# A streaming encoder step: the tail's weights in pairs of tiles, two of its products on rounded and remainder parts

**Profile.** How to read it: one execution, slowest core, us unless ns; L and a number is a source line. 1 busy time by engine, 2 the same in 40 slices (tenths; PEclk the granted TensorE clock), 3 DMA queues, 4 the chain that set the end, 5 groups by cost and what they waited for, 6 DMA issues and landing times. The chain is left out here.

```text
span 1536.2 us, 18489 instructions; the slowest of 8 cores (1513.5 to 1536.2 us)
## 1 busy us (share of the span) xinstructions
PE 1313.8 (86%) x7818; PEld 809.9 (53%) x7818; DVE 575.7 (37%) x1158; ACT 245.6 (16%) x286; POOL 332.7 (22%) x249
## 2 busy tenths in 40 slices
PE   6699889999999898999987989997668667677767
PEld 4388777777778476777753323344214224323411
DVE  2244533222222231322264112437608806824711
ACT  2122322222222121222243000110000000000001
POOL 0143241122223121122101000022223223233320
PEclk9699899999999799999998999999899999989988
DMA  9999666777888777988798999999999999999996
GB/s 292 324 308 311 218 196 207 227 238 228 241 249 242 222 233 240 307 258 262 253 303 266 278 307 307 320 290 337 334 332 343 337 334 334 334 341 332 340 338 210
DMA packets 101834, 436.69 MB, mean 284 GB/s; under 512 B 15742, under 2 KB 16086, under 8 KB 79942
## 3 DMA queue, kind: packets, MB, share of 16 engines
q1 hardware_dynamic: 71128, 260.82, 54.1%
q0 software_dynamic: 23040, 167.78, 32.3%
q10 hardware_dynamic: 7584, 6.91, 1.6%
HBM read 432.13 MB, written 3.34 MB: 283 GB/s over the span
## 5 line engine op out<-in xcount | busy, mean ns | idle before, releaser
L186 POOL TENSOR_TENSOR weight_lo<-weight_raw,weight_hi 128x1024 fp32r<-128x1024 f32 x66 | 159.9, 2423 | 485.0 <-ACT weight_hi L175 485.0
L175 ACT ACTIVATE weight_hi<-weight_raw 128x1024 fp32r<-128x1024 f32 x162 | 171.3, 1059 | 517.8 <-PE psum L334 253.1
L186 DVE TENSOR_TENSOR weight_lo<-weight_raw,weight_hi 128x1024 fp32r<-128x1024 f32 x96 | 120.1, 1257 | 198.3 <-ACT weight_hi L175 198.2
L1317 PE MATMUL psum<-token_hi,pick_tokens 128*128 128x512 f32 x320 | 143.1, 447 | 47.2 <-DVE hidden L1634 47.2
L334 PE MATMUL psum<-xm_hi,weight_hi 128*128 128x264 f32 x800 | 168.2, 292 | 0.0
L1324 PE MATMUL psum<-expert_rows_low,group_weights 128*32 128x512 f32 x320 | 117.6, 703 | 59.2 <-DMA expert_rows_low<-in_expert_v,expert_index 31.6
L334 PE MATMUL psum<-xm_lo,weight_hi 128*128 128x264 f32 x800 | 162.7, 285 | 0.0
L334 PE MATMUL psum<-xm_hi,weight_lo 128*128 128x264 f32 x800 | 162.7, 285 | 0.0
L1324 PE MATMUL psum<-expert_rows_high,group_weights 128*32 128x512 f32 x320 | 114.8, 676 | 27.0 <-DMA expert_rows_high<-in_expert_v,expert_index 27.0
L238 PE MATMUL psum<-weight_raw,const_cond 128*32 128x256 f32 x1536 | 120.0, 413 | 20.1 <-DMA weight_raw<-in_w_ada 20.0
L334 PEld LDWEIGHTS psum<-xm_hi,weight_hi 128*128 128x128 f32 x800 | 124.1, 189 | 20.4 <-issue 18.7
(11 more groups left out here) (240 smaller groups left out, 1508.8 us busy)
## 6 DMA issues: line engine op xcount, KB each, us to landing
weight_raw<-in_w_ada SPq DMA_DIRECT2D x192, 512.0 KB, 7.0
weight_raw<-in_w_wide SPq DMA_DIRECT2D x96, 512.0 KB, 6.8
weight_raw<-in_w_kv SPq DMA_DIRECT2D x48, 512.0 KB, 6.2
weight_raw<-in_w_branch SPq DMA_DIRECT2D x32, 512.0 KB, 11.7
weight_raw<-in_w_out SPq DMA_DIRECT2D x32, 512.0 KB, 6.4
weight_raw<-in_w_peer_query SPq DMA_DIRECT2D x32, 512.0 KB, 6.6
weight_raw<-in_w_kv_first SPq DMA_DIRECT2D x16, 512.0 KB, 8.7
x_features<-in_x_features SPq DMA_DIRECT2D x4, 1056.0 KB, 12.7
```

What stands on the lines that cost most here:

```text
L175: act.activation(self.hi[j % SPLIT][:], self.raw[:, n % RAW], ACT.Copy).then_inc(self.rounded, 1)
L186: eng.tensor_tensor(self.lo[j % SPLIT][:], self.raw[:, n % RAW], self.hi[j % SPLIT][:].bitcast(F32), ALU.subtract).then_inc(self.divided[w ...
L1317: pe.matmul(c.bank(b + q), lhs, x_hi[:, at], start=True, stop=False)
```

**Old kernel.**

- time, median of 3: 1535.25 us
- the profiled execution: its own time / span of its slowest core: 1538.32 / 1536.2 us
- TensorE, VectorE, ScalarE, GpSimd busy: 86%, 37%, 16%, 22% of the span
- DMA, mean over the span: 284 GB/s
- branch products in the tail: 838.2 to 907.4 us
- output products: 908.1 to 964.5 us and to 972 us with the last turn
- query products and what is woven into them: from 972 us
- first gather of expert rows issued: 1007.4 us
- one tail matmul (128x512, float32), median: 592 ns
- 855 to 870 us: DMA share, GB/s: 0.97, 237
- 893 to 908 us: DMA share, GB/s: 0.98, 339
- 944 to 958 us: TensorE busy, DMA share, GB/s: 14.00 of 14.00 us, 0.98, 325

**Task.**

```python
merged = jax.nn.sigmoid(ga) * (ya @ w_branch_fox) + jax.nn.sigmoid(gb) * (yb @ w_branch_band)
x = x + g1 * (merged @ w_out)
xf = _rmsnorm(x, norm_ffn) * (1 + sc2) + sh2
x = x + g2 * _peer(xf, w_query, sub_keys, expert_u, expert_v)   # top-k experts, their rows gathered
```

**Modification.** The tail's weights are laid out in pairs of tiles on the host, 8 KB a row, and one transfer of 1 MB fills two neighbouring ring slots once both are free. A tile that is split frees its slot when its remainder has been subtracted, a whole one when its product is done. The branch and the output tiles are split as in the mix stage, the even ones' remainder by GpSimd and the odd ones' by VectorE; ScalarE also rounds the mixer's output and the turned block, VectorE subtracts. The query tiles stay whole. GpSimd's clearing and the picking matrix come after the last output product. Some buffers move, so that the new ones find room.

```diff
@@ -153,15 +153,21 @@
 
         while self.issued < min(until, len(self.plan)):
             n = self.issued
-            if n >= RAW:
-                before = n - RAW
+            tiles = 2 if n >= self.mix_from else 1
+            for before in range(max(n - RAW, 0), n - RAW + tiles):
                 kind = self.plan[before][0]
                 if kind == "whole":
                     sp.wait_ge(self.whole_used, self.count[before] + 1)
                 else:
                     sp.wait_ge(self.divided[kind], self.cut[before] + 1)
-            sp.dma_start(self.raw[:, n % RAW], self.plan[n][1]).then_inc(self.loaded[n % RAW], 16)
-            self.issued += 1
+            slot = self.raw[:, n % RAW] if tiles == 1 else self.raw[:, n % RAW:n % RAW + 2, :].rearrange("p a n -> p (a n)")
+            sp.dma_start(slot, self.plan[n][1]).then_inc(self.loaded[n % RAW], 16)
+            self.issued += tiles
+
+    def arrived(self, eng, n):
+
+        first = n - n % 2 if n >= self.mix_from else n
+        eng.wait_ge(self.loaded[first % RAW], 16 * (n // RAW + 1))
 
...
+        with ExitStack() as early:
+            ws.take_split_tiles(early, "late_")
...
+                def split_tile(j, i, tiles, x_hi, x_lo):
+                    out = c.bank(j % 2)[0:OWN, :]
+                    if i == 0 and j >= 2:
+                        pe.wait_ge(prod_read, j - 1)
+                    wide_tile(ws, pe, out, x_hi, x_lo, i, tiles)
+                    if i == tiles - 1:
+                        prod_full.append((ws.split_used, ws.used_split))
...
-                own_mixed = lambda i: merged_t[:, i, :]
+                own_hi, own_lo = (lambda buf: lambda i: buf[:, i, :])(merged_hi), (lambda buf: lambda i: buf[:, i, :])(merged_lo)
                 both_mixed = lambda i: mixed[:, i, :]
                 for n in range(NBLK):
                     for r in range(2):
                         for i in range(BRANCH_TILES):
-                            product_tile(2 * n + r, i, BRANCH_TILES, lambda i: y_t[:, r, i, :])
+                            if n == 0 and i == 0:
+                                pe.wait_ge(y_split, r + 1)
+                            split_tile(2 * n + r, i, BRANCH_TILES, lambda i: y_hi[:, r * H + i, :], lambda i: y_lo[:, r * H + i, :])
                     if n:
                         turn(n - 1, merged, OWN, merged_ready, n - 1)
                 for i in range(WIDE_TILES):
@@ -1251,14 +1275,14 @@
                         turn(3, merged, OWN, merged_ready, 3)
                     if i % 2 == 0:
                         pe.wait_ge(turn_read, i // 2 + 1)
-                    product_tile(8, i, WIDE_TILES, own_mixed)
+                    split_tile(8, i, WIDE_TILES, own_hi, own_lo)
                 for n in range(1, NBLK):
                     for i in range(WIDE_TILES):
                         if i == 4:
                             if n == 1:
                                 pe.wait_ge(shift_in, 16)
                             turn(3 + n, x_all, BOTH, modulated, n - 1)
-                        product_tile(8 + n, i, WIDE_TILES, own_mixed)
+                        split_tile(8 + n, i, WIDE_TILES, own_hi, own_lo)
...
             def _(pool):
-                pool.memset(x_all[P // 2:P, :], 0.0).then_inc(cleared, 1)
-                pool.wait_ge(cleared, 1)
+                ws.subtract(pool, "pool", len(ws.split_at))
+                pool.wait_ge(prod_read, 12)
                 pool.memset(wide_w[:], 0.0).then_inc(zeroed, 1)
...
+                def sigmoid(h):
                     act.wait_ge(gates_in[h], 32)
                     at = slice(h * 2 * WIDE, (h + 1) * 2 * WIDE)
                     act.activation(sig[:, :, at], sig[:, :, at], ACT.Sigmoid).then_inc(gated, 1)
+
+                def turned_hi(n):
+                    act.wait_ge(turned, n + 1)
+                    act.activation(merged_hi[:, 4 * n:4 * n + 4, :], c.bank(2 + n % 2)[:, 0:4 * OWN].rearrange("p (i t) -> p i t", t=OWN),
+                                   ACT.Copy).then_inc(turn_hi, 1)
+
+                for r in range(2):
+                    act.activation(y_hi[:, r * H:(r + 1) * H, :], y_t[:, r], ACT.Copy).then_inc(y_rounded, 1)
+                    ws.round(act, first_split + 2 * r + 1)
+                sigmoid(0)
                 for n in range(NBLK):
-
+                    ws.round(act, first_split + 2 * n * BRANCH_TILES + BRANCH_TILES + 2)
+                    if n == 1:
+                        sigmoid(1)
+                    ws.round(act, first_split + 2 * (n + 1) * BRANCH_TILES + 2)
+                    if n:
+                        turned_hi(n - 1)
+                ws.round(act, out_split + WIDE_TILES)
+                turned_hi(3)
+                for n in range(NBLK):
+                    ws.round(act, min(out_split + (n + 1) * WIDE_TILES + 2, len(ws.split_at)))
                     act.wait_ge(x2, n + 1)
                     act.activation(sig[:, 1, blocks[n]], x_own[:, blocks[n]], ACT.Square, accum_out=col[0:OWN, 3 + n:4 + n]).then_inc(squares, 1)
...
                 def keep_turned(w):
 
                     dve.wait_ge(turned, w + 1)
-                    n, rows, into = w % NBLK, OWN if w < NBLK else BOTH, merged_t if w < NBLK else mixed
-                    dve.tensor_copy(into[:, 4 * n:4 * n + 4, :], c.bank(2 + w % 2)[:, 0:4 * rows].rearrange("p (i t) -> p i t", t=rows)).then_inc(turn_read, 1)
+                    n = w % NBLK
+                    if w < NBLK:
+                        dve.wait_ge(turn_hi, w + 1)
+                        dve.tensor_tensor(merged_lo[:, 4 * n:4 * n + 4, :], c.bank(2 + w % 2)[:, 0:4 * OWN].rearrange("p (i t) -> p i t", t=OWN),
+                                          merged_hi[:, 4 * n:4 * n + 4, :].bitcast(F32), ALU.subtract).then_inc(turn_read, 1)
+                    else:
+                        dve.tensor_copy(mixed[:, 4 * n:4 * n + 4, :], c.bank(2 + w % 2)[:, 0:4 * BOTH].rearrange("p (i t) -> p i t", t=BOTH)).then_inc(turn_read, 1)
 
                 dve.memset(col[:], 1.0).then_inc(col_ready, 1)
+                for r in range(2):
+                    mine = slice(r * H, (r + 1) * H)
+                    dve.wait_ge(y_rounded, r + 1)
+                    dve.tensor_tensor(y_lo[:, mine, :], y_t[:, r], y_hi[:, mine, :].bitcast(F32), ALU.subtract).then_inc(y_split, 1)
+                    ws.subtract(dve, "dve", first_split + 2 * r + 1)
+                dve.memset(x_all[P // 2:P, :], 0.0).then_inc(cleared, 1)
                 for n, at in enumerate(blocks):
+                    ws.subtract(dve, "dve", first_split + 2 * n * BRANCH_TILES + BRANCH_TILES + 2)
                     if n % 2 == 0:
                         dve.wait_ge(gated, n // 2 + 1)
                     dve.tensor_tensor(merged[:, at], product(2 * n), sig[:, 0, at], ALU.mult).then_inc(prod_read, 1)
+                    ws.subtract(dve, "dve", first_split + 2 * (n + 1) * BRANCH_TILES + 2)
                     dve.tensor_tensor(part[:, n % 2], product(2 * n + 1), sig[:, 1, at], ALU.mult).then_inc(prod_read, 1)
                     dve.wait_ge(prod_read, 2 * n + 2)
                     dve.tensor_tensor(merged[:, at], merged[:, at], part[:, n % 2], ALU.add).then_inc(merged_ready, 1)
                     if n:
                         keep_turned(n - 1)
+                ws.subtract(dve, "dve", out_split + WIDE_TILES)
                 keep_turned(3)
                 dve.wait_ge(norm_in, 48)
                 dve.scalar_tensor_tensor(out=gain[:], in0=ada_early[:, 2 * D:3 * D], scalar=1.0, in1=gain[:],
@@ -1517,12 +1574,14 @@
                 dve.wait_ge(scaled, 1)
                 for n, at in enumerate(blocks):
 
+                    ws.subtract(dve, "dve", min(out_split + (n + 1) * WIDE_TILES + 2, len(ws.split_at)))
                     dve.tensor_tensor(part[:, n % 2], product(8 + n), ada_early[:, at], ALU.mult).then_inc(prod_read, 1)
                     dve.wait_ge(prod_read, 9 + n)
                     dve.tensor_tensor(x_own[:, at], x_own[:, at], part[:, n % 2], ALU.add).then_inc(x2, 1)
                     dve.wait_ge(x2, n + 1)
                     dve.tensor_tensor(x_norm[:, at], x_own[:, at], gain[:, at], ALU.mult).then_inc(modulated, 1)
                     if n < NBLK - 1:
+                        ws.subtract(dve, "dve", out_split + (n + 1) * WIDE_TILES + 6)
                         keep_turned(4 + n)
...
                 at = (r * NBLK + n) * BRANCH_TILES
-                plan += [("whole", inp["w_branch"][at + i]) for i in range(BRANCH_TILES)]
-        for array in ("w_out", "w_peer_query"):
-            plan += [("whole", inp[array][i]) for i in range(inp[array].shape[0])]
+                plan += [(("pool", "dve")[i % 2], inp["w_branch"][(at + i) // 2]) for i in range(BRANCH_TILES)]
+        plan += [(("pool", "dve")[i % 2], inp["w_out"][i // 2]) for i in range(2 * inp["w_out"].shape[0])]
+        plan += [("whole", inp["w_peer_query"][i // 2]) for i in range(2 * inp["w_peer_query"].shape[0])]
...
+def tile_pairs(tiles):
```

(56 more changed lines are left out.)

**Estimate beforehand.** Transfers were taken to bound the tail until about 893 us, then TensorE. Gains of 2 (wait), perhaps 1 (rows), 2 (branch) and 2 us (output), less 3 to 6 (squares) and 1 (turns), were netted at some 4: 1531 us, range 1518 to 1544.

**Effect.** Run time went up by 1.5%.

The changed kernel took 1558.76 us (median of 7 runs, 1554.81 to 1559.88), the kernel before 1535.32 us beside it (median of 8). The ratio is 1.015, with a 95% interval of 1.0138 to 1.0163: slower by 23 us. The ratios leave out executions in which the cores of one die got a lower clock, so a ratio can differ a little from that of two medians. The profiled execution has a span of 1555.8 us on its slowest core (1544.5 to 1555.8 us over the cores).

What follows compares the result with a forecast made beforehand.

Steps and rivals of the forecast that it cites:

- TensorE needs 1.4 us a tile for six matmuls: Branch and output tiles: six matmuls in place of four, one every 0.23 us, so 1.4 us of TensorE a tile.
- With three part slots four tiles take 6.6 us: Output tiles: rounding 1.06, GpSimd's remainder 2.42, matmuls 1.4, hand-overs 0.3, next odd tile 1.4; 1.65 us a tile.
- The squares hold up the rounding: Output blocks: ScalarE's squares delay the third tile's rounding in three blocks, up to 2 us each; takes back 3 to 6 us.
- The 4 us of the start: Before the first branch matmul: mixer rounding, first rounding and first subtraction, about 4 us, hidden because the transfers bind behind them.
- the wait for weights ends 2 us earlier: Branch part: ring slots come free at the subtraction, so the wait that ended at 892.6 us ends about 2 us earlier.
- Longer rows: Transfers of the tail's weights: longer rows end the branch part's wait for weights perhaps 1 us earlier.
- Turns gain a step: Turns in the tail: each gains a step, a cost of 1 us.
- 2 for the branch tiles: Last eight branch tiles, after the wait for weights: 13.2 us in place of 15.35, a gain of 2 us.
- 2 for the output: Output products: 32 tiles at 1.65 us are 53 us in place of 4 x 13.74, a gain of 2 us.
- Query products don't change: Query products keep their time; the expert gathers start when these end, so the whole shift reaches the kernel's end.
- The way to a slower kernel: Slots and in-order queues of ScalarE and VectorE make output tiles 2.0 us, not 1.7: ten microseconds, 1543 us; slower: 0.26.

**Why the prediction was wrong.**

The change was forecast to take 4 us away, to 1531 us with a range of 1518 to 1544, and added 23: 1558.76 us. The main cause: behind each of the first three output blocks TensorE runs the two tiles that are rounded ahead and then waits for a chain, VectorE's multiply and add of the block's result, ScalarE's square of it, the rounding of the third tile, which stands behind that square in ScalarE's queue, and GpSimd's remainder of 2.4 us. TensorE stood idle for 3.46 us each time and came back, in 23 of 24 cases over the 8 cores, at half its clock, 0.43 us from matmul to matmul in place of 0.23; on the slowest core for 12, 8 and 12 matmuls. The output products took 72.2 us in place of 56.9. With the square put three tiles later in ScalarE's queue alone they took 60.9 us and the kernel 1541.56; with all remainders on VectorE alone they took 58.8 us and the kernel 1535.89; with both, 54.2 us. The two links overlap: alone they are worth 11.3 and 13.4 us, together 18.0.

- **TensorE needs 1.4 us a tile for six matmuls.** Right: 0.23 us from start to start where nothing holds them.
- **With three part slots four tiles take 6.6 us, 1.65 us each.** Wrong. The estimate had GpSimd's 2.42 us in it and VectorE's remainder at nothing, as if the two ran side by side. They exclude each other: a subtraction of VectorE that met one of GpSimd took 2.06 us and ended 1.07 us behind it. With the square out of the way a block of eight tiles took 14.69 us, 1.84 us a tile with the turn and all waits in it, which would be 6 us over 32 tiles. A fourth part slot, the remainders shared as before, left the output products at 64.7 us, with the subtractions longer (3336 and 2335 ns for 2851 and 1813). How much of the 13.4 us is the exclusion and how much GpSimd's longer remainder stays open; a kernel with all remainders on GpSimd was not run.
- **The squares hold up the rounding by up to 2 us in each of three blocks, 3 to 6 us in all.** The place and the mechanism were named, the size was wrong. The delay doesn't end at the rounding, since GpSimd's remainder follows: 3.46 us of idle TensorE. And the clock was left out: in one block 12 matmuls lay 0.43 us apart in place of 0.23, 2.4 us more. Taking the square out of the way gave back 11.3 us.
- **The 4 us of the start hide behind the transfers, and the wait for weights ends 2 us earlier.** The 4 us were right (4.2), but they did not hide: the branch products took no less afterwards, 68.9 us for 67.4. In the median over the cores the last long wait for weights ended 54.2 us behind the barrier in place of 51.2, 3 us later and not 2 earlier. Behind it the products on parts need 3.6 us more, rounding and GpSimd's remainder, before TensorE starts, where whole tiles went straight in. With all remainders on VectorE the start did hide: start and branch products took 67.8 us together, the wait ended at 51.3 us. So it was with GpSimd's share of the remainders that the start no longer hid.
- **Longer rows give perhaps 1 us.** The kernel before with the paired transfers and whole tiles took 67.6 us for the branch products, as before, and 1530.23 us in all, a ratio of 0.9976. There is a small gain, but not in that part, and where it comes from isn't settled.
- **Turns gain a step, 1 us.** About right: the wait for the last turn before the output products can go on was 0.58 us and is 1.50, on one core. But the sum doesn't hold: the gains listed are 7 us at most (2 for the earlier wait, 1 for the rows, 2 for the branch tiles, 2 for the output), and less 3 to 6 for the squares and 1 for the turns they leave 0 to 3 us and not 4.
- **Query products don't change, and the shift reaches the end whole.** Right: 54.2 us for 54.1, and 21.0 us more in the tail up to the experts for 23 us more in the kernel.
- **The way to a slower kernel** was named as slots and in-order queues that make an output tile 2.0 us, for 1543 us. It is the way it went, with 2.26 us a tile; that GpSimd and VectorE stop each other, and that the clock falls, was not in it.

**What to carry to other kernels.**

A product on parts trades TensorE's time for a chain of three engines per tile, and it is that chain that must be costed, queue by queue: put work that nobody waits for, here a square whose sum is wanted at the end, behind the tiles that TensorE needs next. Two engines that exclude each other are worth the sum of their times and not the longer one, and an instruction that is longer while the other engine is busy shows it. To a wait of TensorE add what it can cost to come back, here up to 2.4 us at half clock after 3.5 us of waiting.

**What the runs showed of the hardware.**

- VectorE's subtraction of two tiles in SBUF, 1.22 us alone, took 2.06 and 2.55 us when one of GpSimd was under way, and an addition of 80x512 took 2.19 in place of 0.70. GpSimd's own went from 2.4 to a mean of 3.3 us with four slots. A multiply with one operand in PSUM was not held up by a subtraction of GpSimd under way (0.68 us).
- After 3.46 us without a matmul TensorE went on at half clock for 12 matmuls, about 5 us; another core of the same execution went on at full clock after 3.45 us. With all remainders on VectorE the wait at the same place was 2.37 us, and it went on at full clock; but two blocks later, behind a wait of 2.57 us, four matmuls were at full clock and the next eight 0.43 us apart. So the length of the last wait alone doesn't tell the clock.
